# One layer's memory keys and values as three split passes in a two-model kernel on one Trainium2 core

## The edit

The tiles `memkv 2` and `memkv 3` become split tiles. The memory tokens get a high part `mem2h` and a low part `mem2l` (which takes the place of `mem2`), 512 columns at a time, at a new step `("m2", i)` right behind each `("sq","mixa",i)`: one ScalarE copy that waits for the DMA of `mem2`, and one VectorE subtraction. TensorE runs three fp32r matmuls where it ran one float32 matmul.

```diff
-THREE = [("outa", i) for i in range(1, 4)]
+THREE = [("outa", i) for i in range(1, 4)] + [("memkv", 2), ("memkv", 3)]
...
-    st += late("mixa", down("1"))
+    mixa = late("mixa", down("1"))
+    for i in range(4):
+        mixa.insert(mixa.index(("sq", "mixa", i)) + 1, ("m2", i))
+    st += mixa
...
-        zb("hole5", [P, (2 * NFF - 30) * S - 6 * 16])
+        zb("hole5", [P, (2 * NFF - 38) * S - 6 * 16])
+        mem2h = zb("mem2h", [P, KC, S], F32R)
         mem2 = zb("mem2", [P, KC, S])
         z.close()
+        z, zb = zone()
+        zb("hole6", [P, 2 * NFF + KC, S])
+        mem2l = zb("mem2l", [P, KC, S], F32R)
+        z.close()
...
                     if i == 2:
-                        pe.wait_ge(mem2_here, 16)
-                    ms = lambda k: (mem if i < 2 else mem2)[:, k, :]
-                    if i % 2 == 0:
+                        pe.wait_ge(mem2_low, 4)
+                    ms = lambda k: mem[:, k, :]
+                    if i == 2:
+                        last = feature3(stage, i, 256, two3, None, (mem2h, mem2l))
+                    elif i == 3:
+                        last = token3(stage, i, 256, None, (mem2h, mem2l))
+                    elif i == 0:
...
+                elif s[0] == "m2":
+                    act.wait_ge(mem2_here, 16)
+                    A(flat(mem2h[:, 2 * s[1]:2 * s[1] + 2, :]), flat(mem2[:, 2 * s[1]:2 * s[1] + 2, :]), ACT.Copy)\
+                        .then_inc(mem2_high, 1)
...
+                elif s[0] == "m2":
+                    dve.wait_ge(mem2_high, s[1] + 1)
+                    V.tensor_tensor(pair(mem2l, s[1]), pair(mem2, s[1]), pair(mem2h, s[1]), ALU.subtract)\
+                        .then_inc(mem2_low, 1)
```

More of the change, by code:

```diff
@@ L696, in build @@
         mem_kept, mem2_here = sem("mem_kept"), sem("mem2_here")
+        mem2_high, mem2_low = sem("mem2_high"), sem("mem2_low")
         tapped = sem("tapped")
```

## What the kernel has to compute

```python
def memory_kv(mem, mem_norm, w_mem_kv):
    b, m, _ = mem.shape
    k, v = jnp.split(rmsnorm(mem, mem_norm) @ w_mem_kv, 2, axis=-1)
    return (k.reshape(b, m, N_MEM_HEADS, HEAD_DIM), v.reshape(b, m, N_MEM_HEADS, HEAD_DIM))

def pool_layer(x, mem, mem_norm, norm_mix, w_in, w_group, scale, w_mem_kv, w_out, norm_ffn, w_gu, w_down):
    b, s, _ = x.shape
    proj = rmsnorm(x, norm_mix) @ w_in
    u_pool, q_mem = proj[..., :POOL_WIDTH], proj[..., POOL_WIDTH:]
    pooled = multiscale_pool(u_pool).reshape(b, s, N_POOL_GROUPS, POOL_GROUP)
    grouped = jnp.einsum("bsgc,gcd->bsgd", pooled, w_group).reshape(b, s, POOL_WIDTH) * scale
    mk, mv = memory_kv(mem, mem_norm, w_mem_kv)
    mem_out = memory_attention(q_mem, mk, mv)
    x = x + jnp.concatenate([grouped, mem_out], axis=-1) @ w_out
    return x + swiglu(rmsnorm(x, norm_ffn), w_gu, w_down)
```

## Where the time went without the edit

| | before |
|---|---|
| median of 3 runs | 1108.21 us (1108.11 to 1108.47) |
| profiled execution, span | 1105.9 us |
| TensorE busy | 1080.5 us, 98% |
| VectorE busy | 815.1 us, 74% |
| ScalarE busy | 632.8 us, 57% |
| mean granted TensorE clock | 0.997 of full speed |

### One profiled run, no edit

The page is one execution under the profiler, slowest core; times in us unless marked ns, Lnnn a source line. Parts: engine busy times, 40 slices in busy tenths (PEclk is TensorE's granted clock), DMA queues, the critical chain, the costliest instruction groups (busy, mean ns, idle before and its releaser), DMA issues.

```text
span 1105.9 us, 19448 instructions
## 1 busy us (share of the span) xinstructions
PE 1080.5 (98%) x7444; PEld 980.5 (89%) x7444; DVE 815.1 (74%) x1332; ACT 632.8 (57%) x1046; POOL 98.7 (9%) x112
## 2 busy tenths in 40 slices
PE   8999999999999999999999999999999999999997
PEld 8986999999999999988979888888899778888886
DVE  6856898668777999956765888876756447888654
ACT  6675767556657666644335655545567545555453
POOL 0000211056200333300000000000000000000000
PEclk9999999999999999999999999999999999999999
DMA  9345533455545556456426555445643036554451
GB/s 355 142 165 187 209 136 107 173 192 198 183 161 190 177 180 233 154 182 221 162 77 228 177 191 191 165 158 183 233 149 136 17 117 231 188 191 166 166 189 47
DMA packets 33899, 190.97 MB, mean 173 GB/s; under 512 B 3916, under 2 KB 7268, under 8 KB 16676
## 3 DMA queue, kind: packets, MB, share of 16 engines
q1 hardware_dynamic: 33252, 188.95, 48.4%
q10 hardware_dynamic: 576, 1.05, 0.3%
HBM read 187.86 MB, written 2.12 MB: 172 GB/s over the span
## 4 chain that ended last, share of the span: by engine, by line
PE 70%; DVE 16%; ACT 7%; issue 5%; DMA 1%; DVEq 1%; SPq 0%; ACTq 0%
PE bank L949 26%; PE bank L960 14%; PE bank L961 7%; DVE w_lo L1938 7%; DVE acc L2352 3%; PE S L960 3%; PE bank L1009 3%; ACT w_hi L1498 2%; PE O L960 2%; PE T L960 2%; PE S L961 2%; PE bank L1018 1%; PE O L1394 1%; PE O L961 1%; DVE pr L2332 1%
## 5 line engine op out<-in xcount | busy, mean ns | idle before, releaser
L1938 DVE TENSOR_TENSOR w_lo<-ring,w_hi 128x1024 fp32r<-128x1024 f32 (+2 forms) x354 | 379.3, 1113 | 97.9 <-ACT w_hi L1498 96.7
L1498 ACT ACTIVATE w_hi<-ring 128x1024 fp32r<-128x1024 f32 (+2 forms) x354 | 322.6, 961 | 192.7 <-PE bank L949 125.2
L949 PE MATMUL bank<-xhl,w_hi 128*128 128x256 f32 x1792 | 321.0, 282 | 1.9 <-DVE w_lo L1938 1.5
L949 PEld LDWEIGHTS bank<-xhl,w_hi 128*128 128x128 f32 x1792 | 273.4, 188 | 6.3 <-issue 4.9
L949 PE MATMUL bank<-xhl,w_lo 128*128 128x256 f32 x896 | 250.3, 279 | 0.0
L960 PE MATMUL bank<-hid,w_hi 128*128 128x512 f32 x528 | 184.9, 394 | 3.3 <-DVE w_lo L1938 2.9
L949 PEld LDWEIGHTS bank<-xhl,w_lo 128*128 128x128 f32 x896 | 168.8, 188 | 0.0
L961 PE MATMUL bank<-hid,w_lo 128*128 128x256 f32 x528 | 147.8, 280 | 0.0
L960 PE MATMUL bank<-xhl,w_hi 128*128 128x512 f32 x352 | 124.9, 392 | 1.3 <-DVE w_lo L1938 1.2
L960 PEld LDWEIGHTS bank<-hid,w_hi 128*128 128x128 f32 x528 | 99.2, 188 | 28.5 <-issue 6.0
L961 PE MATMUL bank<-xhl,w_lo 128*128 128x256 f32 x352 | 99.3, 282 | 0.0
(11 more groups left out here) (354 smaller groups left out, 1941.1 us busy)
## 6 DMA issues: line engine op xcount, KB each, us to landing
ring<-w_up SPq DMA_DIRECT2D x22, 1024.0 KB, 4.8
ring<-w_upa SPq DMA_DIRECT2D x22, 1024.0 KB, 4.8
ring<-w_upb SPq DMA_DIRECT2D x22, 1024.0 KB, 4.8
ring<-w_gate SPq DMA_DIRECT2D x12, 1024.0 KB, 4.9
ring<-w_down SPq DMA_DIRECT2D x16, 704.0 KB, 4.0
ring<-w_downa SPq DMA_DIRECT2D x16, 704.0 KB, 4.1
ring<-w_downb SPq DMA_DIRECT2D x16, 704.0 KB, 4.2
ring<-w_xbc SPq DMA_DIRECT2D x6, 1024.0 KB, 5.0
```

The source lines that it names most:

```text
L949: last = mm(out, lhs, rhs, start=(start and k == 0 and (a, b) == (0, 0)), **kw, stop=(whole and k == ks[-1] and (a, b) == (1, 0)))
L1498: A(w_hi[:, q % 2, a:e], raw[:, a:e], ACT.Copy).then_inc(hi_ready, 1)
L1938: last = V.tensor_tensor(w_lo[:, q % 2, a:e], raw[:, a:e], w_hi[:, q % 2, a:e], ALU.subtract)
```

## A guess before measuring

The prediction took TensorE as the bound, busy 1080.5 of 1105.9 us. Token parts 1.7, VectorE's lateness 6.5 (product savings inside) and clock 0.7 sum to 8.9 us, giving a median of 1117.1 us, range 1112.5 to 1120.0.

## Measured

Run time went up by 0.76%.

The changed kernel takes **1116.45 us** (median of 4 runs, 1116.28 to 1117.8) where the kernel before takes 1108.21 us: ratio 1.0076, 95% interval 1.0064 to 1.0088, so 8.2 us slower. The prediction was 1117.1 us, with a range from 1112.5 to 1120.0.

The account below looks back on a forecast made before the run.

Parts of the forecast that it names:

- Token parts: In down1, making the memory tokens' high and low parts delays TensorE by 0.5 + 0.6 + 0.6 = +1.7 us.
- The step that read the handoffs of `down1` as having no slack: In down1, TensorE starts right after w_lo, so VectorE's extra 0.60 us goes straight onto it.
- the rival in which they are free: In down1, the token parts cost nothing and the clock does not fall: 1114.7 us, chance 0.10.
- VectorE's lateness at head 2: Three weight-part pairs in VectorE's dense stretch make head 2's maximum 8.4 us late.
- Both gaps: TensorE waits some 4.3 us ahead of wg 2 and 5.4 us ahead of head 2's transposes.
- The wait at `early`: At 571.52, TensorE's 0.55 us wait goes because outa 1's split has moved away.
- The products: memkv 2 and memkv 3 each save 1.4 us in three passes, -2.8 us together; only memkv 3's 1.4 comes back.
- The clock: Behind the second gap, TensorE's granted clock falls, costing +0.7 us, between 0 and 2.4.
- I expect a fall at the second gap: Ahead of head 2's transposes, a 5.4 us gap brings 3.4 us at half clock, +0.7 us after head 3's wait.
- the rival without a fall: At the gaps, the clock does not fall: 1108.2 + 8.2 = 1116.4 us, chance 0.25.
- The rival with a low clock over both gaps: Over both gaps the clock stays low for longer, adding 1.7 us: 1118.8 us, chance 0.13.
- The other side: At wg 2 and head 2 the weight parts hide and TensorE keeps 2.8 us: 1107.1 or 1105.4 us, chance 0.10.

Follow-up runs that it names:

- e1: The kernel before plus only the memory tokens' high and low parts, memkv 2 and 3 left plain: 1110.45 us, ratio 1.0018 to the kernel before.
- e2: The changed kernel with each step of the token parts one place later, behind down1's next group instead of the squares: 1115.52 us.
- e7: The changed kernel with memkv 2 plain, token parts later, memkv 3's split at pool 1 and outa 1's at wg 1: 1110.82 us.
- e4: The changed kernel with token parts one place later and outa 1's split back at wg 1, where the kernel before has it: 1113.07 us.
- e5: The changed kernel with unused matmuls filling TensorE's gaps, 8 ahead of wg 2 and 11 ahead of head 2's transposes: 1115.87 us.
- e3: The changed kernel with token parts later, memkv 2 and 3 using pool 0's weight parts, their splits omitted and outa 1's back in place: 1107.37 us.
- e6: The changed kernel with memkv 2 plain, token parts later, memkv 3's split at wg 0 and outa 1's at memkv 3: 1106.42 us.
- e8: The changed kernel with both tiles split, token parts later, memkv 3's split at wg 0 and outa 1's at memkv 3: 1109.98 us.
- e9: The kernel of e7 run once more, nothing changed: 1110.77 us in one run.
- e10: The kernel of e8 run once more, nothing changed: 1110.06 us in one run.

## Review

### Why the prediction was right

Point by point, with the changed kernel's trace against that of before:

- **Token parts: +1.7 predicted, 1.72 measured**, in the changed kernel and in e1; gone in e2. The step that read the handoffs of `down1` as having no slack was right, and the rival in which they are free fell. Counted from the same anchor, TensorE is 0.51, 1.12 and 1.71 us late behind the first three pairs of groups: the 0.5, 0.6 and 0.6 of the sum, one by one. The wait of 0.24 us behind the second pair became 0.83, by the 0.60 of VectorE's subtraction.
- **VectorE's lateness at head 2: 8.4 predicted, 8.24 measured.** Both gaps are there, at the places predicted. The experiments show it step by step: head 2's maximum comes 14.60 us behind `pool 0`'s start before, 18.06 with one pair ahead of it (e7), 20.52 with two (e4), 22.84 with three. In e7 and e4 alike `pool 0` starts at 547.98; the two maxima, e7's first:

```profile
566.04 0.69 DVE L2288 TENSOR_REDUCE st<-S 128x2 f32<-128x512 f32 x1
568.50 0.69 DVE L2281 TENSOR_REDUCE st<-S 128x2 f32<-128x512 f32 x1
```

- **The wait at `early`: -0.55 predicted, -0.71.** From head 3's transposes to `outa 0`'s start it was 3.37 us. In e5, where the clock is whole, it is 2.66: the row's idle time is a little less than what its removal gives.

```profile
578.17 0.66 PE L1387 MATMUL T<-cst,pr 128*128 128x128 f32 x4 [1.10 <-DVE pr L2313]
...
580.83 3.62 PE L1062 MATMUL bank<-mixa,ring 128*128 128x256 f32 x16
```

- **The products: mis-sized.** The prediction took 1.4 us a group from `pool 0`'s length, as 5.6 us; its rows give 5.69, and the memory groups take 5.8 and save 1.2. The matmuls of `pool 0` come in steps of some 117 ns, those with `mem2h` and `mem2l` in steps of 119 to 120. The Trainium skill, "FP8 and Floating Point Precision", section "TensorE Precision Notes", counts four passes for true FP32. Three of four would save 1.75 us a group, an estimate from that page; the rows here show 1.2, and that decides. That `memkv 2`'s saving is lost and `memkv 3`'s stays was right, and e3 shows both.
- **The clock: +0.7 predicted, 0.4 measured, and at another place.** The step "I expect a fall at the second gap" failed: the clock fell at the first already, and again at the second. The first fall stretched `wg 2` by 2.3 us and the `O` products behind it by 0.8 (1.87 us of work instead of 1.01), and this is why the second gap is 2.26 us and not 5.4: the lateness is VectorE's, and TensorE's slow work lies inside it. The second fall's 1.3 us in `wg 1` lie inside head 3's wait, as the prediction had it: its transposes come 3.49 us behind head 2's, in e5 3.48. Only the rest is paid: 581.33 - 578.30 = 3.03 us to `outa 0` against e5's 2.66, that is 0.4.

The sum by the trace is 1.72 + 8.24 - 0.71 - 1.2 + 0.4 = 8.45 us, against 8.4 from the end of the first wait in `down1` to the end of the span. The prediction's 8.9 is too high by the clock (0.3), the lateness and the wait (0.3), less the products (0.2). The errors are small, but some of the closeness is luck: the median alone fits the rival without a fall (1116.4 us) better than the forecast (1117.1), and it is the clock of 0.50 in the trace that rules this rival out. A term for one fall behind a gap of 5.4 us came near what two falls around smaller gaps cost.

**What the text had wrong beside the sum.** The rival with a low clock over both gaps had the mechanism of the trace, but its price of 1.7 us was wrong, since the first fall costs nothing ahead of a longer wait. The other side was also mis-priced: "TensorE would keep its 2.8" overlooks that head 2's transposes wait for VectorE's softmax as soon as `memkv 2` is shorter (1.13 us in e3). With both splits hidden and the token parts free, that case is e3's 1107.4 us, not 1105.4. Its condition was well put: e6 hides its split, and apart from e3, which leaves work out, it is the only one here that is faster than before.

The Trainium skill, "TensorE: Matmul & The Clock Gate", section "HAM oscillation — how this bites in real kernels", tells of a kernel that waits some 3 to 5 us for DMA between its bursts: the array is back at half clock after each wait, and each burst starts cold. The waits of 3.7 to 3.8 us here agree, in three traces of three. The section speaks of long waits only. The fall behind 1.92 us at 7.19, which the prediction took as agreeing, and the falls behind 2.97 and 2.98 us go beyond it, and e8, with a wait of 2.98 us and a clock of 1.00, doesn't contradict it.

### What to carry to other kernels

A cheaper product is not yet a gain: follow the engine that prepares its operands in program order, from the row ahead of the first new instruction to the next place where the bound engine waits for it, and count lateness there. Where an instruction is placed automatically by a rule about buffers, look for a place with slack on the preparing engine: here the same instructions gave 1106.4 or 1110.8 us. And a slow stretch of the bound engine inside a longer wait for another engine is free, so don't add up its price and the wait's.

### What the runs showed of the hardware

- A wait of 3.7 to 3.8 us of TensorE was followed by half clock in each of the three traces that have one (after, e2, e4). Waits of 2.97 and 2.98 us were followed by a fall in three traces (e7, e9, e10) and not in a fourth (e8), with e8 and e10 the same program.
- Near the start, a wait of 1.75 us was followed by a clock of 0.50 over two windows in e2, one of 1.92 us by 0.77 and 0.66 in the kernel before, and one of 2.48 us by 0.73 and 0.70 in e8, while e3, which waited 1.74 us ahead of 10.51, kept 1.00. Such a fall alone doesn't set how late the start is: the first wait in `down1` ends at 472.50, 473.10 and 473.62 in the traces with one (before, e8, e2), and between 472.60 and 473.27 in those without.
- A group as 48 fp32r matmuls in place of 16 float32 ones saved 1.2 of 7.0 us (17%), and its length depends a little on the operands: 117 ns a matmul in `pool 0`, 119 to 120 in the memory groups. In e3 the memory tokens met the weight parts of `pool 0`'s tile, and `memkv 2` took 5.79 us as in the changed kernel (553.52 to 559.31), so the weight tile is not the reason. The reason stays open.
